# An encoder step on one core: attention merged in twos, the start, the pool unit and the partition sums rearranged

### Which function is being tuned?

```python
def trunk_layer(h, p, hist_k, hist_v, hist_u, pos0, lw):
    z = rmsnorm(h, lw['g_mix']) @ lw['w_in']            # q | k | v | u | g_a | g_b
    a, new_k, new_v = window_attention(q, k, v, hist_k, hist_v, lw['sinks'])   # 64-query blocks, 128 keys, ALiBi, sinks
    a = a @ lw['w_branch_a']
    d = pool_mix(u, hist_u, pos0)                       # means over 2/4/8/16 tokens minus the token
    b = (einsum(d, lw['pool_group_w']) * lw['pool_scale']) @ lw['w_branch_b']
    h = h + (sigmoid(g_a) * a + sigmoid(g_b) * b) @ lw['w_out']
    h = h + square(relu(rmsnorm(h, lw['g_mlp']) @ lw['w_up'])) @ lw['w_down']
    gate = sigmoid(rmsnorm(h, lw['g_ple']) @ lw['w_ple_gate'])
    e = rmsnorm(p @ lw['w_ple_proj'], lw['g_ple_post'])
    return h + gate * e                                 # then a final rmsnorm; K, V and pool tails are outputs too
```

### What was edited?

- Scores: the queries are no longer padded. Each score product takes 64 rows of queries and keys, the two key heads of a pair go to two banks (`s_ps`, `m_ps`), and two groups are done at once at every even step. The value product is also done for two groups at once, at even steps. The bias and the sinks are loaded in the new order, in eight and four DMAs.
- Start: `p_in` is loaded first on the SP queue and the first two weight tiles on the ACT queue; x part 0 goes ahead of the second half of unit 0, and unit 2 is loaded and split in halves. The warm-up products are 12 of 256 columns where they were 8 of 512.
- x squares: VectorE adds all sixteen; GpSimd added eight before. GpSimd begins with the embedding's squares when K and V are taken, and no longer clears `q`.
- The normalisation's Newton steps stand ahead of the next weight split.
- Pool unit: the last chunk's mean and low part go ahead of the weight split and of the loop.
- The embedding unit uses `t_ps`, `o_ps` and `m_ps` for outputs 4 to 6.
- Partition sums 1 to 3 are split in a high and a low part, two rounded products with ones.

```diff
@@ -137,8 +139,12 @@
 X_PARTS = 8
-WARM = 8
-FIRST_PIECES = (0, HALF // 2, HALF)
+HALVED = 3
+WARM, WARM_COLS = 12, 256
+FIRST_PIECES = (0, KP * P, HALF // 2, HALF)
+
+
+SUM_AT = 12
 Y_PARTS = ((0, 1), (1, 2), *((c, c + 2) for c in range(2, KD, 2)))
@@ -200,7 +205,7 @@
             with ExitStack() as earlier:
-                q = sb("q", 2 * KA * T, F32, earlier)
+                q = sb("q", KA * T, F32, earlier)
             b_hi, b_lo = sb("b_hi", KA * T, F32R, early), sb("b_lo", KA * T, F32R, early)
@@ -248,10 +254,14 @@
         acc = [psum(f"acc{i}") for i in range(BANKS)]
-        s_ps, t_ps, o_ps, m_ps = psum("s_ps"), psum("t_ps"), psum("o_ps"), psum("m_ps")
+        sm_ps = ctx.enter_context(nc.psum_tensor("sm_ps", [P, 2 * 512], F32))
+        s_ps, m_ps = sm_ps[:, 0:512], sm_ps[:, 512:1024]
+        scores = (s_ps, m_ps)
+        t_ps, o_ps = psum("t_ps"), psum("o_ps")
         first_bank = (*acc, s_ps, t_ps, o_ps, m_ps)
...
         sums = (m_ps, s_ps)
+        embed_spare = {4: t_ps, 5: o_ps, 6: m_ps}
         raw_in = [sem(f"raw_in{i}") for i in range(RAW)]
@@ -334,9 +345,12 @@
                 nc.sync.dma_start(h[:, i * n:(i + 1) * n], x[:, i * n:(i + 1) * n]).then_inc(x_in[i], 16)
-            for a, z, done in zip(FIRST_PIECES, (*FIRST_PIECES[1:], UNIT), (quarter_in, first_in[0], raw_in[0])):
-                load_part(U_FIRST, a, z, done)
+            for k in range(KP):
+                nc.sync.dma_start(p_first[:, tt(k)], p_in[:, tt(k)]).then_inc(p_in_first[k], 16)
+            load_part(U_FIRST, FIRST_PIECES[1], FIRST_PIECES[2], quarter_in)
+            load_part(U_FIRST, FIRST_PIECES[2], HALF, first_in[0])
             load_x(0)
+            load_part(U_FIRST, HALF, UNIT, raw_in[0])
             load_x(1)
@@ -344,11 +358,24 @@
                 load_x(i)
-            load(2, stored(2), 2)
-            for dst, src in ((pscale, post_scale), (sink, sinks), (icnt, inv_count), (ident, ident_in),
-                             (hst, hist), (bias, alibi)):
+            load_part(2, 0, HALF, first_in[2])
+            load_part(2, HALF, UNIT, raw_in[2])
+            for dst, src in ((pscale, post_scale), (icnt, inv_count), (ident, ident_in), (hst, hist)):
                 nc.sync.dma_start(dst[:, :], src).then_inc(const_in, 16)
             load(3, stored(3), 3)
+            for n in range(4 * NPAIR):
+                p, side, odd = n // 4, n // 2 % 2, n % 2
+                to, of = (slice(h * CHUNK, (h + 1) * CHUNK) for h in (odd, side))
+                at, half = p * QPP, QPP // 2
+                nc.sync.dma_start(
+                    bias[to, (at + side * half) * KEYS:(at + (side + 1) * half) * KEYS].rearrange(
+                        "t (c k) -> t c k", c=half),
+                    alibi[of, at * KEYS:(at + QPP) * KEYS].rearrange(
+                        "t (c o k) -> t c o k", c=half, o=2)[:, :, odd, :]).then_inc(const_in, 16)
+            for n in range(4):
+                side, odd = divmod(n, 2)
+                to, of = (slice(h * CHUNK, (h + 1) * CHUNK) for h in (odd, side))
+                nc.sync.dma_start(sink_in[to, side * KA:(side + 1) * KA], sinks[of, :]).then_inc(const_in, 16)
             sp.wait_ge(used, 2)
@@ -373,13 +400,6 @@
         def _(pool):
-            nc.gpsimd.memset(odd_sum, 0.0).then_inc(xodd, 1)
-            for n in range(KD // 2):
-                pool.wait_ge(xs, 2 * n + 2)
-                pool.wait_ge(xodd, n + 1)
-                nc.gpsimd.tensor_tensor(odd_sum, odd_sum, x_square(2 * n + 1), ALU.add).then_inc(xodd, 1)
-            pool.wait_ge(xodd, KD // 2 + 1)
-
             def embedding_square(n, src, square):
@@ -388,14 +408,23 @@
             pool.wait_ge(ml, 2)
+            pool.wait_ge(taken, U_Q - U_KV)
             for c in range(KA):
...
                 embedding_square(c, e_first[:, tt(c)], e_sq_first)
-            pool.wait_ge(e_add, KA)
-            nc.gpsimd.memset(q[:, :], 0.0).then_inc(q_zero, 1)
+            pool.wait_ge(const_in, CONSTS)
+            for n in range(4):
+                if n:
+                    pool.wait_ge(sink_done, n)
+                side, odd = divmod(n, 2)
+                rows = slice(odd * CHUNK, (odd + 1) * CHUNK)
+                nc.gpsimd.tensor_copy(
+                    sink[rows, :].rearrange("t (p s c) -> t p s c", p=NPAIR, s=2)[:, :, side, :],
+                    sink_in[rows, side * KA:(side + 1) * KA].rearrange("t (p c o) -> t p c o", p=NPAIR, o=2)[:, :, :, odd]
+                ).then_inc(sink_done, 1)
             def probabilities(g):
@@ -444,12 +474,12 @@
                         pe.wait_ge(lo_done, 2 * u + (half - 1))
-                    if k == 0 and not (isinstance(chunk, int) and chunk + o < BANKS):
+                    if k == 0 and o not in spare and not (isinstance(chunk, int) and chunk + o < BANKS):
                         pe.wait_ge(taken, chunk + (o - BANKS + 1))
...
                     at = (2 * parity + half) * HALF + (t % 8) * P
-                    out = acc[(bank + o) % BANKS][:, 0:T]
+                    out = spare.get(o, acc[(bank + o) % BANKS])[:, 0:T]
                     m = moving(o, k) if moving else k
@@ -469,20 +499,15 @@
                 mm.then_inc(n_mm, 1)
+            def split_sum(n):
+
+                pe.wait_ge(part_l, n)
+                pe.wait_ge(n_var, n - 1)
+                for i, part in enumerate((part_hi, part_lo)):
+                    mm = nc.tensor.matmul(sums[n % 2][:, 0:T], ones_r[:, :], part[:, :], start=i == 0, stop=i == 1)
+                mm.then_inc(n_mm, 1)
+
             def step(i):
-                if 0 <= i - 3 < NG:
-                    g = i - 3
-                    b, p = GROUPS[g]
-                    pe.wait_ge(at_tc, g + 1)
-                    if g:
-                        pe.wait_ge(at_l, g)
-                    src = prob_t[:, (g % 2) * QPP * P:(g % 2 + 1) * QPP * P].rearrange(
-                        "k (c s t) -> k c s t", c=QPP, s=2)
-                    for side in range(2):
-                        at = (b * NPAIR + p) * P + side * HD
-                        out = o_ps[side * HD:(side + 1) * HD, 0:QPP * CHUNK].rearrange("d (c t) -> d c t", c=QPP)
-                        mm = nc.tensor.matmul(out, vt[:, at:at + HD], src[:, :, side, :], start=True, stop=True)
-                    mm.then_inc(at_o, 1)
                 if 0 <= i - 2 < NG:
@@ -492,32 +517,50 @@
                     mm.then_inc(at_t, 1)
-                if i < NG:
-                    b, p = GROUPS[i]
+                if i % 2 == 0 and i < NG:
                     if i:
...
                         pe.wait_ge(v_copy, 3)
-                    if b == 0:
-                        pe.wait_ge(taken, U_Q - U_KV + (p + 1) * QPP)
-                    kc = p * KX + window(b)
-                    for c in range(QPP):
-                        qc = ((p * QPP + c) * NB + b) * P
-                        mm = nc.tensor.matmul(s_ps[:, c * KEYS:(c + 1) * KEYS], q[:, qc:qc + P],
-                                              kx[:, kc:kc + KEYS], start=True, stop=True)
+                    for g in (i, i + 1):
+                        b, p = GROUPS[g]
+                        if b == 0:
+                            pe.wait_ge(taken, U_Q - U_KV + (p + 1) * QPP)
+                        kc = p * KX + window(b)
+                        for c in range(QPP // 2):
+                            qc = ((p * QPP // 2 + c) * NB + b) * P
+                            at = g % 2 * PAIR + c * KEYS
+                            for side in range(2):
+                                rows = slice(side * HD, (side + 1) * HD)
+                                mm = nc.tensor.matmul(scores[side][:, at:at + KEYS], q[rows, qc:qc + P],
+                                                      kx[rows, kc:kc + KEYS], start=True, stop=True)
                     mm.then_inc(at_qk, 1)
+                if i % 2 == 0 and 0 <= i - 4 < NG:
+                    pe.wait_ge(at_tc, i - 2)
+                    if i > 4:
+                        pe.wait_ge(at_l, i - 4)
+                    for g in (i - 4, i - 3):
+                        b, p = GROUPS[g]
+                        src = prob_t[:, (g % 2) * QPP * P:(g % 2 + 1) * QPP * P].rearrange(
+                            "k (s c t) -> k s c t", s=2, c=QPP)
+                        for side in range(2):
+                            at = (b * NPAIR + p) * P + side * HD
+                            out = o_ps[side * HD:(side + 1) * HD, g % 2 * PAIR:(g % 2 + 1) * PAIR].rearrange(
+                                "d (c t) -> d c t", c=QPP)
+                            mm = nc.tensor.matmul(out, vt[:, at:at + HD], src[:, side, :, :], start=True, stop=True)
+                    mm.then_inc(at_o, 1)
             pe.wait_ge(warm, 1)
             for n in range(WARM):
-                mm = nc.tensor.matmul(s_ps[:, :], w_lo[:, 3 * HALF:3 * HALF + P],
-                                      w_lo[:, 3 * HALF:3 * HALF + 512], start=True, stop=True)
```

(153 more changed lines are left out.)

23 lines of the change are left out of this document (11 added, 12 removed).

### What does the profiler show before the change?

One profiled execution on the slowest core, in us unless ns is written; L12 is line 12 of the kernel. 1 busy time (PEld: TensorE's weight loads), 2 busy tenths in 40 slices (PEclk: granted clock), 3 DMA queues, 4 the chain that ended last, 5 costly groups with the idle time before them and its releaser, 6 DMA issues.

```text
span 1678.5 us, 28890 instructions
## 1 busy us (share of the span) xinstructions
PE 1663.4 (99%) x11292; PEld 1650.0 (98%) x11292; DVE 851.1 (51%) x1178; ACT 669.3 (40%) x974; POOL 84.1 (5%) x76
## 2 busy tenths in 40 slices
PE   9999999999999999999999999999999999999997
PEld 8999999999999999999999999999999999999997
DVE  7568644444445556444334443344433444465765
ACT  6245534343433444433223433334433333444442
POOL 3325000000000003000000000000000000000000
PEclk9999999999999999999999999999999999999999
DMA  9432544444445444444444444444444444444431
GB/s 348 163 126 102 209 148 147 146 149 147 147 151 187 150 150 151 150 150 150 150 150 150 150 146 146 149 147 147 148 146 148 150 149 149 150 150 151 151 125 63
DMA packets 39832, 255.43 MB, mean 152 GB/s; under 512 B 5488, under 2 KB 7280, under 8 KB 10096
## 3 DMA queue, kind: packets, MB, share of 16 engines
q1 hardware_dynamic: 35856, 246.86, 41.2%
q10 hardware_dynamic: 3936, 8.03, 1.3%
HBM read 250.29 MB, written 4.58 MB: 152 GB/s over the span
## 4 chain that ended last, share of the span: by engine, by line
PE 95%; POOL 2%; DVE 1%; DMA 1%; SPq 0%; issue 0%; ACT 0%; DVEq 0%; POOLq 0%
PE acc L454 31%; PE acc L456 31%; PE acc L455 31%; DMA raw<-in_weights 1%; POOL esum L388 1%; PE s_ps L506 1%; POOL e_sq_first L386 0%; POOL prob_t L380 0%; DVE h L1277 0%; PE o_ps L484 0%; PE t_ps L493 0%; DVE w_lo L908 0%; POOL q L398 0%; SPq L335 0%; ACT w_hi L655 0%
## 5 line engine op out<-in xcount | busy, mean ns | idle before, releaser
L655 ACT ACTIVATE w_hi<-raw 128x1024 fp32r<-128x1024 f32 x460 | 485.3, 1059 | 878.3 <-PE acc L456 877.0
L454 PE MATMUL acc<-xa_hi,w_hi 128*128 128x320 f32 x2112 | 654.9, 310 | 2.6 <-DVE w_lo L908 1.4
L455 PE MATMUL acc<-xa_lo,w_hi 128*128 128x320 f32 x2112 | 652.6, 309 | 0.0
L456 PE MATMUL acc<-xa_hi,w_lo 128*128 128x320 f32 x2112 | 652.6, 309 | 0.0
L908 DVE TENSOR_TENSOR w_lo<-raw,w_hi 128x1024 fp32r<-128x1024 f32 x460 | 548.1, 1232 | 13.9 <-ACT w_hi L655 13.5
L454 PEld LDWEIGHTS acc<-xa_hi,w_hi 128*128 128x128 f32 x2112 | 396.5, 188 | 4.0 <-DVE w_lo L908 2.0
L455 PEld LDWEIGHTS acc<-xa_lo,w_hi 128*128 128x128 f32 x2112 | 396.5, 188 | 0.3
L456 PEld LDWEIGHTS acc<-xa_hi,w_lo 128*128 128x128 f32 x2112 | 396.4, 188 | 0.0
L454 PE MATMUL acc<-xb_hi,w_hi 128*128 128x320 f32 x1280 | 395.8, 309 | 0.0
L455 PE MATMUL acc<-xb_lo,w_hi 128*128 128x320 f32 x1280 | 395.5, 309 | 0.0
L456 PE MATMUL acc<-xb_hi,w_lo 128*128 128x320 f32 x1280 | 395.5, 309 | 0.0
(11 more groups left out here) (184 smaller groups left out, 919.1 us busy)
## 6 DMA issues: line engine op xcount, KB each, us to landing
raw<-in_weights SPq DMA_DIRECT2D x229, 1024.0 KB, 4.8
h<-in_x SPq DMA_DIRECT2D x8, 320.0 KB, 7.7
h<-in_x ACTq DMA_DIRECT2D x1, 2560.0 KB, 11.3
out_y<-h ACTq DMA_DIRECT2D x7, 320.0 KB, 2.5
raw<-in_weights SPq DMA_DIRECT2D x3, 512.0 KB, 7.2
e_spill<-e_first SPq DMA_DIRECT2D x1, 1280.0 KB, 11.4
e<-e_spill ACTq DMA_DIRECT2D x1, 1280.0 KB, 6.0
raw<-in_weights SPq DMA_DIRECT2D x2, 256.0 KB, 4.5
```

Source lines behind the costliest of these rows:

```text
L454: nc.tensor.matmul(out, w_hi[:, at:at + P], x_hi[:, m * T:(m + 1) * T], start=k == 0, stop=False)
L455: nc.tensor.matmul(out, w_hi[:, at:at + P], x_lo[:, m * T:(m + 1) * T], start=False, stop=False)
L456: mm = nc.tensor.matmul(out, w_lo[:, at:at + P], x_hi[:, m * T:(m + 1) * T], start=False, stop=k == depth - 1)
L655: nc.scalar.activation(w_hi[:, dst:dst + HALF], raw[:, src:src + HALF], ACT.Copy).then_inc(hi_done, 1)
```

### How long did it take before?

| | |
|---|---|
| median of 3 runs | 1680.82 us (1680.78 to 1680.97) |
| profiled execution: its own time, its span | 1680.3 us, 1678.5 us |
| granted TensorE clock | 0.998 of full speed |
| PE busy | 1663.4 us, 99% of the span |
| DVE busy | 851.1 us, 51% |
| ACT busy | 669.3 us, 40% |
| POOL busy | 84.1 us, 5% |
| DMA | 255.43 MB, 152 GB/s in the mean; 348 GB/s in the first 42 us |

### Faster or slower?

The kernel needs nearly the same time, 0.33% less.

| | before | after |
|---|---|---|
| median | 1680.79 us | 1675.28 us |
| ratio, 95% interval | | 0.9967 (0.9956 to 0.9978) |
| profiled execution: its own time, its span | 1680.3 us, 1678.5 us | 1675.31 us, 1673.5 us |
| granted TensorE clock | 0.998 | 0.998 |

The account below looks back on a forecast made before the run. TensorE, busy for 99% of the span, was taken as the bound. Waits 3.5, start 0.9, attention 4.4 and partition sums 1.3 us sum to 10.1 us saved, so 1670.7 us, range 1668.2 to 1674.2 us.

Parts of the forecast that it names:

- merged attention saves 4.4 us: Attention's ten groups: half-height scores save 0.8 us a pair, merged switches and value products about 0.2; 5.0 us, 4.4 counted.
- Everything starts 0.9 us earlier: Kernel start: with p_in first and a smaller first weight piece, everything was estimated to start 0.9 us earlier.
- The wait for the keys goes: First stretch: TensorE's 1.1 us wait for the scaled keys, which VectorE reaches late, was to go.
- the eight extra adds on VectorE fit: Ahead of the keys: with GpSimd starting later, VectorE was to fit eight more adds, so the 1.1 us wait goes.
- the product of 0.54 us dropped from the first partition sum: First partition sum: one of two 0.54 us products dropped, part of 1.3 us for the partition sums.
- The pool unit's wait goes: Pool unit: TensorE's 0.6 us wait was to go because the last pool chunk moves ahead of a weight split.
- The clearing of the queries: First query unit: TensorE's 1.4 us wait for the clearing of the padded queries was to disappear.
- the embedding unit: Embedding unit: TensorE's 0.6 us wait was to go because spare banks are used.
- the three split sums: Partition sums 1 to 3: each becomes two single-pass products, saving about 0.25 us each.

### Why was the prediction right in direction and wrong in size?

The main cause of the 5.5 us gain is less work and fewer waits on TensorE, which is busy for 99% of the span: 1.8 us from the attention steps, 1.6 us because the queries are no longer padded and cleared, 0.7 us in the embedding unit, 0.7 us from three cheaper partition sums and 0.7 us between unit 1 (the first weights of K and V) and the first query unit, less 0.7 us lost at the start. These are read from the two traces, whose executions differ by 5.0 us. The forecast was 10.1 us; 4.6 us are missing. The largest part of them, 2.6 us, was lost in the attention, where TensorE stood still because VectorE and ScalarE, slowed by GpSimd, could not keep up with the shorter steps.

- **The step that failed most: merged attention saves 4.4 us.** It saved 1.8 us. TensorE's own work was sized well in the sum: where nothing held TensorE up it did save 4.4 us, with twelve of GpSimd's twenty pool additions left out. The parts of that sum were off both ways. The forecast had 0.8 us for the scores of a pair of groups and 0.2 us for the rest; the scores saved 0.53 us (1.62 us to 1.09 us), and two steps together 0.95 us (4.24 us before, 3.29 us with those additions left out), so 0.4 us came from the rest. That two errors met is luck. What failed is that the step gave the other engines no term, and so took it for granted that they would keep pace. With two groups done at every even step, TensorE needs 17.3 us for two units and their steps where it needed 18.2 us. VectorE and ScalarE took 19.0 us for two of the units in which GpSimd forms the wide pool sums, before as after, and that stood in the trace of the kernel before. The second step in that stretch was 1.7 us late, just the difference, and in all TensorE lost 2.5 us waiting for probabilities. With the reciprocal and the probabilities moved forward the time fell by only 0.2 us, since the waits turned up at the scores and in the pool unit. With the twelve additions left out it fell by 2.6 us, to 1672.70 us, and all waits for probabilities went. GpSimd's own queue was not what held TensorE up there: before both waits GpSimd was idle, for 0.3 and 0.7 us, until VectorE's reciprocal came. So the round of VectorE and ScalarE, made long by GpSimd at its side, is the limit there. The order of TensorE's own work has some worth all the same: with a pair's value product put ahead of the transposes, so that it runs during the wait, 0.8 us of that stretch came back.
- **"Everything starts 0.9 us earlier": wrong in sign.** The first product did begin 1.0 us earlier (4.26 us against 5.24 us). But by the times from issue to landing the first half of unit 1 landed at 12.1 us (4.04 and 8.1 us) where it had landed at 10.4 us (3.22 and 7.2 us), VectorE's chain began 1.6 us later, and unit 1 0.7 us later. With the old loads and warm-up put back the kernel took 1674.06 us, 1.2 us less. Which of the reordered loads is slow was not tried. The size of the loss has chance in it: in the profiles of six kernels with the new order unit 1 began between 14.03 and 15.00 us, against 14.07 us before.
- **The wait for the keys goes, since "the eight extra adds on VectorE fit": half wrong.** The additions stand 0.6 us apart on VectorE, ahead of the norm, and they did fit in one sense: from VectorE's first weight split to the norm's reciprocal it took 26.3 us, and 26.4 us before. But that stretch began 1.6 us later, and half of the 1.1 us wait stayed. With eight of the additions on GpSimd again the stretch was 0.7 us shorter, the wait was gone, and the time was 1674.77 us. Of the product of 0.54 us dropped from the first partition sum only 0.1 us came through: VectorE made the low part of the next weights behind the additions, and TensorE's weight load waited 0.55 us for it. With the old start put back this wait was gone too.
- **The pool unit's wait goes: half wrong.** 0.3 us of it stayed, and 0.16 us came two outputs later.
- **The clearing of the queries (1.4 us), the embedding unit (0.6 us), the three split sums (0.25 us each): right.** They gave 1.6, 0.7 and 0.25 us each.

The three causes that were tested alone give 1.2, 0.5 and 2.6 us, 4.3 us of the missing 4.6 us. Together they were not tried. Each kernel spread by 0.5 to 1.3 us between its executions (the slow one left out), which is as much as the smallest of the three, so that one rests on its trace.

### What carries over to other kernels?

When work is taken off the engine that is busy for 99%, count for each stretch how long the others need for one round, with their neighbours running, and take the saving only down to that round. A wait that vanishes when an operation is moved in a queue, and turns up at the next place, points to a round that is too long, and not to a wrong order. At the start, what mattered here is when the first operand of the longest chain landed; the first product came 1.0 us earlier, and nothing came of it.

### What did the runs show of the hardware?

VectorE's instructions with two inputs in SBUF grow when GpSimd works beside them: the 128x1024 split from 1.22 to 1.46 us in the mean and the 128x320 subtraction `d_lo` from 0.48 to 0.76 us; these are means, with and without twelve of GpSimd's twenty additions. An instruction with one input in PSUM did not grow. The subtraction for the attention's low part, two instructions in 0.74 us, ran once wholly beside GpSimd's additions (115.71 to 119.17 us) and once with GpSimd idle:

```profile
116.64 0.74 DVE L1093 TENSOR_TENSOR a_lo<-o_ps,a_hi 128x256 fp32r<-128x256 f32 x2
...
156.80 0.74 DVE L1093 TENSOR_TENSOR a_lo<-o_ps,a_hi 128x256 fp32r<-128x256 f32 x2
```

By the Trainium skill, SBUF — State Buffer, section "SBUF: two separate sides", VectorE and GpSimd share a port pair. An instruction of VectorE with two SBUF inputs, against one of GpSimd that reads SBUF, holds the pair until it ends, or waits until the other has ended. The trace agrees in which instructions grow.

The scores' 16 records of 64 rows took 1.09 us when the products on the two halves of the rows took turns, and 1.19 us when two products on one half came before two on the other. Before the change, 8 records of 128 rows took 0.81 us in the same measure. The Trainium skill, TensorE: Matmul & The Clock Gate, section "Why this matters for your kernels", puts the gain of small products on different row groups down to their running at once, and gives one product of 32 rows alone the time of a full one. Carried over to 64 rows, the second order should have cost about 1.4 us, an estimate: 13 of the 16 records would take a full record's time of 0.11 us (0.89 us for eight in the chain of waits), and three, where the half changes, would overlap. The run measured 1.19 us, and the measurement decides.
